# Where the weighing of two attention branches' probabilities runs: VectorE or GpSimd

### What is the reference?

```python
p_c = softmax(mask(q @ k_cmp * scale)); o_c = p_c @ v_cmp
p_s = softmax(mask(q @ k_sel * scale)); o_s = p_s @ v_sel
p_w = softmax(mask(q @ k_win * scale)); o_w = p_w @ v_win
...
return gates[..., 0:1] * o_c + gates[..., 1:2] * o_s + gates[..., 2:3] * o_w
```

### Which lines change?

The multiplication of `prob` moves from `weigh` on VectorE to a loop on GpSimd, in the same order of groups and query blocks. VectorE signals `weights_ready` when the factors `rsc` are there, GpSimd waits for that and signals `probs_ready`. The compressed branch stays on VectorE and gets its own semaphore, `stacks_ready`; the `PT` step of TensorE waits for the one that belongs to its branch. GpSimd's roots for the next norm stand behind the loop.

```diff
@@ GpSimd
             load_p(2)
+            for g in range(NG):
+                for qt in range(MT):
+                    pool.wait_ge(weights_ready, g * MT + qt + 1)
+                    r = rsc[qt].rearrange("p (h i) -> p h i", i=3)[:, :, 1:3]
+                    to = [P, HPG, 2, (qt + 1) * P]
+                    nc.gpsimd.tensor_tensor(prob[qt], prob[qt], r.unsqueeze(3).to_broadcast(to), ALU.mult)\
+                        .then_inc(probs_ready, 1)
             for m in range(MT):
                 rsqrt(ms[:, m:m + 1], rstd[:, m:m + 1], 1)
@@ VectorE, weigh(g, qt)
                     link(nc.vector.reciprocal(rsc[qt], lsum[qt]))
-                    link(nc.vector.tensor_tensor(rsc[qt], rsc[qt], bgate[:, qt, 3 * HPG * g:3 * HPG * (g + 1)],
-                                                 ALU.mult))
+                    dve.wait_ge(*weights_on(nc.vector.tensor_tensor(
+                        rsc[qt], rsc[qt], bgate[:, qt, 3 * HPG * g:3 * HPG * (g + 1)], ALU.mult)))
...
-                    nc.vector.tensor_tensor(pcs[qt][:, :, 1, 0:NCMP].bitcast(F32R), pc, pcs[qt][:, :, 0, 0:NCMP],
-                                            ALU.subtract)
-                    reached = pr_on(nc.vector.tensor_tensor(
-                        prob[qt], prob[qt], r[:, :, 1:3].unsqueeze(3).to_broadcast([P, HPG, 2, K]), ALU.mult))
-                    dve.wait_ge(*reached)
+                    dve.wait_ge(*stacks_on(nc.vector.tensor_tensor(
+                        pcs[qt][:, :, 1, 0:NCMP].bitcast(F32R), pc, pcs[qt][:, :, 0, 0:NCMP], ALU.subtract)))
@@ TensorE, PT
-                    pe.wait_ge(probs_ready, g * MT + qt + 1)
+                    pe.wait_ge(stacks_ready if key == "c" else probs_ready, g * MT + qt + 1)
```

More of the change, by code:

```diff
@@ L678, in build @@
         probs_ready = sem("probs_ready")
+        weights_ready = sem("weights_ready")
+        stacks_ready = sem("stacks_ready")
         probsT_ready = sem("probsT_ready")
@@ L1484, in sparse_attention @@
             def sparse_attention():
-                blk_on, sc_on, pr_on, yg_on = (
-                    signal(blocks_ready), signal(scores_done), signal(probs_ready), signal(group_gated_ready))
+                blk_on, sc_on, weights_on, stacks_on, yg_on = (
+                    signal(blocks_ready), signal(scores_done), signal(weights_ready), signal(stacks_ready),
+                    signal(group_gated_ready))
                 def cmp_lo(i):
@@ L1607, in weigh @@
                 def weigh(g, qt):
-                    K = T if qt else P
                     dve.wait_ge(exps_done, (g * MT + qt + 1) * HPG)
                     link(nc.vector.reciprocal(rsc[qt], lsum[qt]))
-                    link(nc.vector.tensor_tensor(rsc[qt], rsc[qt], bgate[:, qt, 3 * HPG * g:3 * HPG * (g + 1)],
-                                                 ALU.mult))
+                    dve.wait_ge(*weights_on(nc.vector.tensor_tensor(
+                        rsc[qt], rsc[qt], bgate[:, qt, 3 * HPG * g:3 * HPG * (g + 1)], ALU.mult)))
                     r = rsc[qt].rearrange("p (h i) -> p h i", i=3)
```

### What did one profiled run look like?

The page is one execution under the profiler, slowest core; times in us unless marked ns, Lnnn a source line. Parts: engine busy times, 40 slices in busy tenths (PEclk is TensorE's granted clock), DMA queues, the critical chain, the costliest instruction groups (busy, mean ns, idle before and its releaser), DMA issues.

```text
span 897.1 us, 12520 instructions
## 1 busy us (share of the span) xinstructions
PE 867.4 (97%) x5030; PEld 754.3 (84%) x5030; DVE 575.8 (64%) x892; ACT 488.4 (54%) x728; POOL 37.8 (4%) x49
## 2 busy tenths in 40 slices
PE   5999999999989999899999999999999999999995
PEld 5998988888889889899898878888888887888884
DVE  4984566544667763575675755697648538677675
ACT  5534343336555765658686745755554447756630
POOL 1000000000010000000000001100020000000002
PEclk9999999999999999899999999999999999999999
DMA  8755445444555775343422454675665525455411
GB/s 312 268 189 188 146 137 187 153 141 163 185 192 190 259 255 197 126 135 118 142 95 94 142 187 126 218 272 187 220 207 183 188 94 195 180 188 178 152 47 47
DMA packets 81176, 154.35 MB, mean 172 GB/s; under 512 B 3744, under 2 KB 11936, under 8 KB 81120
## 3 DMA queue, kind: packets, MB, share of 16 engines
q1 hardware_dynamic: 79760, 149.24, 49.0%
q0 software_dynamic: 1360, 4.33, 1.5%
HBM read 152.51 MB, written 1.05 MB: 171 GB/s over the span
## 4 chain that ended last, share of the span: by engine, by line
PE 91%; DVE 3%; ACT 2%; DMA 2%; issue 1%; POOL 0%; SPq 0%; POOLq 0%; DVEq 0%; ACTq 0%
PE acc L1952 10%; PE acc L1953 10%; PE acc L1954 10%; PE acc L1961 8%; PE acc L1962 8%; PE acc L1963 8%; PE acc L1935 8%; PE acc L1937 8%; PE acc L1936 8%; PE misc L1981 3%; PE misc L2097 2%; DMA raw<-in_ret_w_in_dram 2%; DVE wlo L1303 1%; PE misc L2086 1%; ACT whi L871 1%
## 5 line engine op out<-in xcount | busy, mean ns | idle before, releaser
L1303 DVE TENSOR_TENSOR wlo<-raw,whi 128x2048 fp32r<-128x2048 f32 (+1 forms) x145 | 316.9, 2203 | 97.5 <-ACT whi L871 96.7
L871 ACT ACTIVATE whi<-raw 128x2048 fp32r<-128x2048 f32 (+1 forms) x145 | 267.1, 1848 | 156.8 <-PE acc L1954 67.8
L1952 PE MATMUL acc<-whi,xhiA 128*128 128x512 f32 x240 | 96.4, 402 | 0.0
L1953 PE MATMUL acc<-wlo,xhiA 128*128 128x512 f32 x240 | 93.6, 390 | 0.0
L1954 PE MATMUL acc<-whi,xloA 128*128 128x512 f32 x240 | 93.5, 390 | 0.0
L1935 PE MATMUL acc<-whi,xhiA 128*128 128x512 f32 x208 | 81.4, 391 | 0.0
L1937 PE MATMUL acc<-whi,xloA 128*128 128x512 f32 x208 | 81.0, 390 | 0.0
L1936 PE MATMUL acc<-wlo,xhiA 128*128 128x512 f32 x208 | 80.9, 389 | 0.0
L1961 PE MATMUL acc<-xhiC,whi 128*128 128x256 f32 x256 | 74.4, 290 | 3.5 <-issue 3.5
L1961 PE MATMUL acc<-xhiA,whi 128*128 128x256 f32 x256 | 72.9, 285 | 1.6 <-DVE wlo L1303 1.4
L1962 PE MATMUL acc<-xloC,whi 128*128 128x256 f32 x256 | 73.5, 287 | 0.0
(11 more groups left out here) (281 smaller groups left out, 1758.6 us busy)
## 6 DMA issues: line engine op xcount, KB each, us to landing
raw<-in_w_in_dram SPq DMA_DIRECT2D x36, 1024.0 KB, 5.2
raw<-in_ret_w_in_dram SPq DMA_DIRECT2D x22, 1024.0 KB, 5.2
raw<-in_nsa_w_in_dram SPq DMA_DIRECT2D x16, 1024.0 KB, 5.2
raw<-in_kv_w_dram SPq DMA_DIRECT2D x12, 1024.0 KB, 5.7
raw<-in_ret_w_out_dram SPq DMA_DIRECT2D x8, 1024.0 KB, 5.1
raw<-in_ple_w_gate_dram SPq DMA_DIRECT2D x8, 1024.0 KB, 5.6
raw<-in_nsa_w_out_dram SPq DMA_DIRECT2D x8, 1024.0 KB, 5.1
raw<-in_cmp_w_k_dram SPq DMA_DIRECT2D x4, 1024.0 KB, 5.2
```

The lines of the kernel that those rows point to most:

```text
L871: nc.scalar.activation(whi[plan.slot[c]][:, 0:size], raw[c % RAW_SLOTS][:, 0:size], ACT.Copy).then_inc(hi_done, 1)
L1303: nc.vector.tensor_tensor(wlo[plan.slot[c]][:, 0:size], raw[c % RAW_SLOTS][:, 0:size], whi[plan.slot[c]][:, 0:size].bitcast(F32), ALU.subt ...
L1952: nc.tensor.matmul(o, xh, hi[:, j, off:off + cols], start=start, stop=False)
L1953: nc.tensor.matmul(o, xh, lo[:, j, off:off + cols], start=False, stop=False)
```

### How fast was the old version?

| What | Before |
|---|---|
| time, median of 3 | 897.24 us |
| profiled execution, its own time | 898.93 us |
| its span in the trace | 897.1 us |
| TensorE matmul (PE) busy | 867.4 us (97%) |
| VectorE (DVE) busy | 575.8 us (64%) |
| ScalarE (ACT) busy | 488.4 us (54%) |
| GpSimd (POOL) busy | 37.8 us (4%) |
| weighing of the wide branches, L1622 on DVE | 8 operations, 1.22 us (four) and 2.29 us (four), starting from 387.4 to 503.3 us |
| chain that ended last, by engine | PE 91%, DVE 3%, ACT 2%, DMA 2% |

### What was predicted before the run?

The prediction took TensorE, busy throughout both attention stretches shown, to bound the kernel where the change acts. A gain of 0 us and a cost of 0 us on the path gave 897.3 us, range 895.5 to 900.0.

### Did it help?

Change in run time: +0.15%.

| | before | changed |
|---|---|---|
| time, median of 20 runs | 897.41 us (895.56 to 899.82) | 899.06 us (896.91 to 900.54) |
| ratio, 95% interval | | 1.0015 (1.0008 to 1.0022) |
| profiled execution: time, span | 898.93, 897.1 us | 898.11, 896.3 us |
| VectorE (DVE) busy | 575.8 us | 581.9 us |
| GpSimd (POOL) busy | 37.8 us | 59.7 us |

The changed kernel is slower by 0.15%, about 1.3 us (0.0015 x 897.4); the two medians lie 1.65 us apart. VectorE lost eight products and is busier than before.

A forecast was written before the change was run, and what follows sets the result against it.

The forecast's parts named there:

- TensorE sets the time here and VectorE's 14.0 us of weighing lie off the path: In both attention stretches shown, TensorE is always busy; removing 14.0 us of products from VectorE gains 0 us.
- GpSimd ends its product before TensorE transposes the result: In the attention, GpSimd's product ends before TensorE's transposes, with 4.1 us to spare for query block 1, 3.2 for 0.
- taking the weighing away frees VectorE: In the attention, moving eight products to GpSimd takes 14.0 us off VectorE, an engine that nobody waits for.
- The prediction's rival: GpSimd's broadcast product takes about 9.6 us, delaying transposes and weights' remainders: about 905 us; slower by over 0.2% given 0.18.
- VectorE's 12 to 13 us of idle time per stretch of 36 to 37 us take up any shift: In the attention, weights' remainders on VectorE may shift by some us; its idle time per stretch absorbs that.
- The cost, put at 0 us: On the path through the attention, moving the product to GpSimd was to cost 0 us.

### Why was the prediction right?

- That TensorE sets the time here and VectorE's 14.0 us of weighing lie off the path was right, and it is the main cause of the outcome. With the product left out on both engines the kernel took 897.89 us against 897.04 us, ratio 1.0005 (0.9994 to 1.0016), and from the first weighing to the last sum that waited for TensorE 498.40 us passed, as before the change; with the change it is 498.43 us.
- That GpSimd ends its product before TensorE transposes the result was right, and its durations were overestimated: 2.40 and 4.8 us were expected for query blocks 0 and 1, and 1.94 and 3.64 us measured. GpSimd ended 3.6 and 5.2 us ahead of the transposes, where 3.2 and 4.1 us were expected.
- That taking the weighing away frees VectorE was wrong, though no cost of it was found in the attention. While GpSimd multiplies, VectorE's next operation of certain kinds stands still until the product ends: pairs of casts of 0.29 us took 1.87 and 3.58 us. VectorE lost 14.0 us of products and gained 19.4 us of standing still; its busy time rose from 575.8 to 581.9 us. The prediction's rival named such a hold-up, of the remainders of weights on VectorE behind a GpSimd product twice as long, with about 905 us. It had it from the Trainium skill alone (SBUF — State Buffer, "Who interferes with whom"), for VectorE operations with two SBUF inputs; with GpSimd's product started behind the casts the trace bears it out, with 4.98 us for a remainder of 2.29 us. In the changed kernel the remainders kept their 2.29 us, and the product was not that long. When GpSimd did the product twice, the kernel took 919.98 us, beyond the 905 us.
- That VectorE's 12 to 13 us of idle time per stretch of 36 to 37 us take up any shift was the weak step; the shift was small enough by luck. What counts is the idle time ahead of the one operation that TensorE's order depends on. VectorE's gating product, which empties a PSUM bank for the transposes, waited 0.91 us for TensorE before and does not wait now: that idle time is used up. It starts 2.57 us ahead of the transposes (439.17 - 436.60), where it started 2.68 us ahead (440.74 - 438.06), so what is left is the time from its end (437.28) to the transposes, 1.9 us. With the product done twice VectorE was held for another 3.6 us after query block 1, and TensorE waited 14.3 us in the attention, of it 0.4 us for GpSimd and the rest for VectorE's gating product and for the copies that ScalarE makes behind it.
- The cost, put at 0 us, missed a term that lies outside the attention. The changed kernel takes 1.3 us more (0.7 to 2.0 us by the interval), again so when it was run a second time (ratio 1.0014; 1.1 us at equal granted clock, plus or minus 0.4), and not with the product back on VectorE (0.9994). The traces show 0.76 us of it at the end: an 8 KB packet of instructions more, loaded during the output's last store, whose last part lands 2.95 us after its issue, not 2.19. In the source GpSimd's program is the only one that the change makes longer, and the profiles with the product done once, twice and three times have 17, 17 and 18 such packets where the kernel before has 16; that the packet is part of GpSimd's program, and that it is what delays the store, was not shown directly. The remaining half microsecond is within the intervals, and its place was not found: the start of the kernel and the falls of the granted clock differ by about a microsecond from one execution to the next.

### What carries over to other kernels?

Work taken from an engine that nobody waits for gains nothing, and a run that simply leaves the work out shows that without a search for a better place. An elementwise product moved from VectorE to GpSimd need not run beside VectorE: look at the next VectorE operation, and count the longer GpSimd time against VectorE where that operation is one that is held. Started where VectorE waited for TensorE anyway, half of the products here held nothing. Measure slack at the operation whose result the bounding engine takes next, not as idle time summed over a stretch.

### What did the runs show of the hardware?

- A GpSimd product held a VectorE cast of 60 columns (3.58 us for a pair of 0.29 us), a subtraction of two SBUF inputs with 60 columns (3.58 in place of 0.22 us) and one with 2,048 columns (4.98 in place of 2.29 us), each at least up to the end of the GpSimd instruction.
- Operations that read scores from PSUM were not held: a sequence of six took 1.57 us (433.15 to 434.72) while GpSimd's product, done three times, ran from 429.12 to 435.02, and 1.57 us (457.78 to 459.35) in the kernel before, with GpSimd idle.
- Products of the same size took GpSimd different times: 128x1024 took 1.94 us with one full input and a broadcast factor and 2.40 us with two full inputs.
- In the three profiles where a packet of instructions was loaded during the output's last store, that store's last part landed 2.89 to 2.95 us after its issue, in the five others 2.19 to 2.20 us. The Trainium skill (Runtime: NRT & Kernel Launch, "Instruction fetch mechanics") calls the cost of crossing from one block of instructions to the next mostly hidden; no run here shows what the other packets cost, and the one that met the last store went with 0.76 us in the changed kernel.
